# Down-projection tiles of the small experts requested by ScalarE instead of the sync engine

### What is the reference?

```python
D_MODEL, MOE_GROUPS, MOE_EPG, MOE_HIDDEN = 1024, 4, 8, 256

def hier_moe(x, w_rg, b_rg, w_re, b_re, w_gate, w_up, w_down):
    ...
    for gi in range(MOE_GROUPS):
        e0 = gi * MOE_EPG
        wg = jnp.where(g_sel[:, None] == gi, w_grp, 0.0).astype(x.dtype)
        hg = (jax.nn.silu(jnp.einsum('td,edf->tef', xt, w_gate[e0:e0 + MOE_EPG]))
              * jnp.einsum('td,edf->tef', xt, w_up[e0:e0 + MOE_EPG]))
        y = y + jnp.einsum('tef,efd->td', hg * wg[..., None], w_down[e0:e0 + MOE_EPG])
```

### What was edited?

The sync engine no longer requests the down tiles of the small experts. In its step x ScalarE requests the down tile of expert x+2, on its own queue, after it has copied the low rows of expert x+1 and before it rounds the input window of expert x+3. It first waits until the slot's previous tile (the down tile of x-1) is counted as used. Gate and up requests stay on the sync engine in their order.

```diff
@@ class SmallExperts
+    def load_down(self, act, x, i):
+
+        ring, at = self.c.ring, self.down_tile(x)
+        self.used(act, at - RING, i)
+        src = self.down(x + self.unroll * i, 0)
+        act.dma_start(ring.view(at, 2, D), src).then_inc(ring.full[at % RING], 16)
+
     def scalar_step(self, act, x, i):
@@
         if 0 <= x + 1 < n:
             self.used(act, self.gate_tile(x + 1) + 1, i)
             nc.scalar.activation(self.rows[0:self.W, (x + 1) % 2, :], c.psum[self.W:, (x + 1) % 2, :], ACT.Copy).then_inc(self.lows_taken.sem, 1)
+        if 0 <= x + 2 < n:
+            self.load_down(act, x + 2, i)
         if x + 3 < n:
@@ def sparse_experts
     if ahead:
         way = SmallExperts(c, p0, n, unroll, xg, outT, (gate_tile, down_tile), landed, used, cnt_i, off_i)
+        way.down = down
@@ def load_weights, def expert
                             tile(p0 + 2 + 3 * x, gate(e + 1, 0))
                             tile(p0 + 3 + 3 * x, up(e + 1, 0))
-                        tile(p0 + 2 + 3 * x + (2 if x + 1 < n else 0), down(e, 0))
                         return
```

### What did one profiled run look like?

The page is one execution under the profiler, slowest core; times in us unless marked ns, Lnnn a source line. Parts: engine busy times, 40 slices in busy tenths (PEclk is TensorE's granted clock), DMA queues, the critical chain, the costliest instruction groups (busy, mean ns, idle before and its releaser), DMA issues.

```text
span 2435.9 us, 38979 instructions
## 1 busy us (share of the span) xinstructions
PE 2268.2 (93%) x14370; PEld 2028.2 (83%) x14370; DVE 1814.0 (74%) x2078; ACT 1414.6 (58%) x1590; POOL 71.2 (3%) x122
## 2 busy tenths in 40 slices
PE   7879999998899999988999998889999999999998
PEld 6779999877799998977899897878788887888876
DVE  5577887646778776885566688558888888888886
ACT  4456665445466664464333346437777777777775
POOL 0100000101000002000000200000000000000000
PEclk9999999999999999999999999999999999999999
DMA  7339999631299996533355652419899999999993
GB/s 252 133 116 367 394 385 354 171 107 43 100 363 383 380 369 164 197 104 121 122 189 166 160 181 92 138 38 364 330 338 391 343 356 381 336 390 338 344 394 114
DMA packets 253814, 609.46 MB, mean 250 GB/s; under 512 B 11216, under 2 KB 103200, under 8 KB 229008
## 3 DMA queue, kind: packets, MB, share of 16 engines
q1 hardware_dynamic: 247776, 590.84, 66.6%
q0 software_dynamic: 5248, 13.25, 2.4%
q10 hardware_dynamic: 560, 2.10, 0.2%
HBM read 605.11 MB, written 1.05 MB: 249 GB/s over the span
## 4 chain that ended last, share of the span: by engine, by line
PE 75%; DVE 14%; ACT 5%; issue 4%; DVEq 2%; ACTq 0%; DMA 0%; POOLq 0%
PE psum L137 16%; PE psum L139 16%; PE psum L138 16%; PE psum L2334 9%; PE psum L2367 8%; DVE weight_ring_rounded L116 2%; DVE h_cf L3294 1%; PE psum L936 1%; ACT weights_high_rounded L2423 1%; ACT scores L970 1%; ACT weights_high_rounded L2068 1%; PE psum L2875 1%; PE psum L2015 1%; PE psum L913 1%; PE psum L922 1%
## 5 line engine op out<-in xcount | busy, mean ns | idle before, releaser
L2073 DVE TENSOR_TENSOR weight_ring_rounded<-weight_ring,weights_high_rounded 128x2048 fp32r<-128x2048 f32 x264 | 603.9, 2290 | 100.9 <-ACT weights_high_rounded L2068 100.7
L2068 ACT ACTIVATE weights_high_rounded<-weight_ring 128x2048 fp32r<-128x2048 f32 x264 | 504.8, 1916 | 146.6 <-PE psum L139 132.7
L2428 DVE TENSOR_TENSOR weight_ring_rounded<-weight_ring,weights_high_rounded 128x2048 fp32r<-128x2048 f32 x128 | 292.4, 2285 | 100.8 <-ACT weights_high_rounded L2423 100.8
L137 PE MATMUL psum<-weights_high_rounded,scores_rounded 128*128 128x512 f32 (+1 forms) x768 | 291.4, 379 | 8.1 <-issue 4.3
L139 PE MATMUL psum<-weights_high_rounded,scores_rounded 128*128 128x512 f32 (+1 forms) x768 | 287.0, 374 | 0.0
L138 PE MATMUL psum<-weight_ring_rounded,scores_rounded 128*128 128x512 f32 (+1 forms) x768 | 286.5, 373 | 0.0
L2334 PE MATMUL psum<-weights_high_rounded,scores_rounded 128*128 128x256 f32 x1024 | 265.9, 297 | 7.6 <-DVE scores_rounded L2511 6.1
L2367 PE MATMUL psum<-xT_high,weight_ring 128*128 128x128 f32 x2048 | 243.4, 277 | 19.4 <-issue 18.6
L139 PE MATMUL psum<-weights_high_rounded,xT_rounded 128*128 128x512 f32 (+3 forms) x688 | 260.8, 379 | 0.0
L2367 PEld LDWEIGHTS psum<-xT_high,weight_ring 128*128 128x128 f32 x2048 | 237.1, 194 | 22.7 <-issue 21.5
L2334 PE MATMUL psum<-weight_ring_rounded,scores_rounded 128*128 128x256 f32 x1024 | 255.5, 286 | 0.0
(11 more groups left out here) (591 smaller groups left out, 4106.3 us busy)
## 6 DMA issues: line engine op xcount, KB each, us to landing
weight_ring<-in_moe_w_gate_dram SPq DMA_DIRECT2D x152, 1024.0 KB, 7.1
weight_ring<-in_moe_w_up_dram SPq DMA_DIRECT2D x152, 1024.0 KB, 9.2
weight_ring<-in_moe_w_down_dram SPq DMA_DIRECT2D x152, 1024.0 KB, 8.6
weight_ring<-in_w_in_dram SPq DMA_DIRECT2D x20, 1024.0 KB, 7.2
weight_ring<-in_ffn_w_gate_dram SPq DMA_DIRECT2D x11, 1024.0 KB, 5.3
weight_ring<-in_ffn_w_up_dram SPq DMA_DIRECT2D x11, 1024.0 KB, 5.3
weight_ring<-in_ffn_w_down_dram SPq DMA_DIRECT2D x11, 1024.0 KB, 4.9
weight_ring<-in_w_out_dram SPq DMA_DIRECT2D x8, 1024.0 KB, 5.1
```

The costliest lines, as they stand in the source:

```text
L137: nc.tensor.matmul(out, lh, rh, start=start, stop=False)
L2068: self.c.nc.scalar.activation(ring.high(self.s0 + q, 1, SLOT), ring.view(self.p0 + q, 1, SLOT), ACT.Copy).then_inc(ring.high_ready, 1)
L2073: self.c.nc.vector.tensor_tensor(ring.low(self.p0 + q, 1, SLOT), ring.view(self.p0 + q, 1, SLOT), ring.high(self.s0 + q, 1, SLOT).bitcast( ...
L2428: self.c.nc.vector.tensor_tensor(ring.low(tile, 1, SLOT), ring.view(tile, 1, SLOT), ring.high(s, 1, SLOT).bitcast(F32), ALU.subtract).then ...
```

### What were the times without the change?

| | before |
|---|---|
| median of three runs | 2442.65 us (2441.14 to 2442.95) |
| profiled execution, its own time | 2438.0 us |
| its span in the trace | 2435.9 us |
| TensorE matmul busy, share of the span | 2268.2 us, 93% |
| TensorE weight load busy | 2028.2 us, 83% |
| VectorE busy | 1814.0 us, 74% |
| ScalarE busy | 1414.6 us, 58% |
| weight queue of the sync engine | 590.84 MB |
| 235 to 300 us (first stage): TensorE busy, transfer share, rate | 62.41 of 65 us, 0.99, 393 GB/s |
| 735 to 800 us (second stage): the same | 62.54 of 65 us, 0.99, 386 GB/s |

### What happened to the run time?

About level: a run takes 0.35% more time than it did.

The changed kernel takes 2452.11 us (median of 20 runs, 2443.1 to 2458.24) against 2442.84 us for the kernel before (20 runs, 2436.24 to 2447.89): a ratio of 1.0035, 95% interval 1.0026 to 1.0044. It is slower by about 9 us.

The account below looks back on a forecast made before the run. The prediction took TensorE to set the pace in the two small-expert stages. Its terms, ScalarE's request 0 us and gate and up requests 0 us, summed to 0, giving 2443 us, between 2434 and 2453.

Parts of the forecast that it names:

- likeliest case: Whole kernel: terms sum to 0, time stays the same at 2443 us; chance of the same 0.49.
- the rival that it named for a slower kernel: Small-expert stages: second queue slows arrival of TensorE's instructions, 18 gaps grow by half, 9.3 us: 2452 us; slower 0.28.
- The request fits into ScalarE's idle time: 0 us: ScalarE, small experts: idle 2.0 us per expert waiting for TensorE's transposes, so the added request costs 0 us.
- the estimate of 0.3 to 0.8 us: ScalarE, per expert: estimated cost of one added down request with a little register work, 0.3 to 0.8 us.
- A down tile asked for later is still early: Down tiles: requested about two and a half experts ahead, landing after 8.6 us, so early even one expert later.
- Gate and up are requested when they were, and the gate tile comes sooner: 0 us: Sync engine's queue: request times stay, gate tile lands sooner with less queued before it; ScalarE was not waiting: 0 us.
- the 18 gaps before the down products: TensorE, two small-expert stages: "issue" idle time, 7.9 us in 8 pieces and 10.7 us in 10, no weight wait.

### Why was the prediction right or wrong?

The prediction's likeliest case, 2443 us and no change, was 9 us off: the changed kernel took 2452.11 us. The range, 2434 to 2453 us, held that by 0.9 us, and the rival that it named for a slower kernel, that TensorE's instructions arrive later, was the right one.

- **Main cause.** TensorE stands longer for its instructions before the gate products. Idle time there went from 7.6 to 17.1 us, the gaps before the down products shrank by 3.1 us, and the two stages of the small experts grew by 8.4 us in the profiled executions; the medians differ by 9.3 us. TensorE's program code comes in by transfers of 16 KB. At 15 places where such a packet is due near the request for a gate tile, it started 0.14 us after that request before (median) and 1.21 us after the change, and the gaps there went from 5.8 to 15.8 us. With the code left out that TensorE jumps over (the one for experts with more than 64 tokens, of which there are none here), both kernels lose these gaps but for 1.4 us, and the difference between them falls from 9.3 to 3.9 us.
- **The request fits into ScalarE's idle time: 0 us.** Right. The request took ScalarE about 0.5 us, within the estimate of 0.3 to 0.8 us, and ScalarE went on waiting 1.9 us per expert for TensorE. With the same request on ScalarE's queue 3.2 us behind the gate request, the kernel took 2440.83 us, no slower than before.
- **A down tile asked for later is still early.** Right. With the down request behind gate and up on the sync engine's own queue the kernel took 2440.4 us.
- **Gate and up are requested when they were, and the gate tile comes sooner: 0 us.** This is the step that failed. The gate request did keep its place (0.37 us after the start of a down product in both kernels), but the step took the down request for a matter of slack alone and gave its new moment, 0.1 us behind the gate request on a second queue, no price. The instruction packet due there started a microsecond later, and that is the larger part of the loss. The gate tile itself landed in 8.6 us instead of 7.1 (median of the whole kernel); that is the moment's doing and not the second queue's alone, since it landed in 6.8 us with ScalarE's request 3.2 us behind, in 7.0 us with it 0.8 us behind, and in 7.3 us with all three requests on one queue. With the branches in, the later gate tile itself shows in no wait of TensorE. The Trainium skill says in "DMA: Bandwidth & Descriptors", under "Issuing engines are not separate DMA queues", that requests of several engines run on the same transfer engines and save only the time to issue them. This trace agrees in that the second queue brought no rate: 375 GB/s in the first stage after 393 before.
- **The rival's place was luck.** The prediction counted the 18 gaps before the down products (18.6 us) and let them grow by half. They came to 15.1 us. It was the gaps before the gate products that grew, which it had not counted. The 2452 us it gave for this case agree with the measurement in size, but by another set of gaps.
- **The moment, not the second queue alone.** The second queue with the request 3.2 us behind the gate request cost nothing (2440.83 us), and neither did three requests together on one queue (2440.4 us, the down request 1.0 us behind the gate request). With ScalarE's request 0.8 us behind, the kernel took 2447.63 us beside 2444.2 us for the kernel before, and 1.9 us ahead 2442.44 us; neither is clear of noise. A request 0.1 us behind on the same queue was not run, so queue and moment are not fully told apart.
- **Open.** By what path the requests hold the instruction packet back, and how the remaining 3.9 us split up. Without the code that TensorE jumps over, ScalarE waits 10.9 us for gate tiles in the changed kernel and 0.0 us in the one before, and TensorE's idle time before the transposes behind it grows by 2.0 us. In the profiled executions the part after the second stage is also longer in all five kernels with ScalarE's requests (1512.8 to 1514.5 us) than in the three without (1508.5 to 1509.6 us); with one execution each, and 2440.83 us for one of the five, it is not shown to be a cost of the change.

### What carries over to other kernels?

A request that is moved to another engine's queue has two new properties, its queue and its moment; price both, and look at what else falls due in that microsecond, TensorE's own instructions among it. A wait that the profile ends with a result that the instruction does not need, or with "issue", at the same place of the program every few rounds, can be instruction supply, as it was here: compare it with the packets of the instruction queue before looking for a faster transfer. Here the branch that no expert took cost 33.6 us, over three times what the change moved; without it a kernel is right only for inputs with at most 64 tokens per expert.

### What did the runs show of the hardware?

- A jump over code that is not taken cost TensorE about a microsecond where an instruction packet started late (1.06 us on average at 15 places of the changed kernel): without the code for experts with more than 64 tokens the kernel before went from 2443.49 to 2409.88 us, and 50 of 168 instruction packets went with it. Its down products then followed each other evenly, by the chain of waits:

```profile
250.41 3.57 PE psum L2367 x32
258.06 3.57 PE psum L2367 x32
265.71 3.57 PE psum L2367 x32
```

  That is 7.65 us per expert. The Trainium skill says in "Runtime: NRT & Kernel Launch", under "Instruction fetch mechanics", that a taken branch to a page not yet held forces a fetch before the program goes on. The 33.6 us agree with that.
- A tile's landing time depends on the moment of a request on another queue: in kernels that asked for the same bytes, gate tiles landed in 8.6 us (median of the whole kernel) with ScalarE's request 0.1 us behind the gate request, in 8.2 us with it 1.9 us ahead, in 7.0 us with it 0.8 us behind and in 6.8 us with it 3.2 us behind.
